# One 2 MB weight transfer sent as twelve: five of 1 to 6 rows and seven of 16 rows, rows eight apart

## The chip, the cores and the metric

One core of one Trainium2 chip runs the whole kernel. The metric is the device time of one execution in microseconds (us): the median of three runs of the kernel before was 1122.12 us (1120.21 to 1122.36). Lower is better.

## The reference, cut to what matters

One decoder layer over 256 positions with a width of 1024, all in 32-bit floats. A mixer (mLSTM heads and block attention) comes first, then a mixture of experts, then a gated per-layer embedding. The mixture of experts holds nearly all of the bytes:

```
for e in range(32):                       # every expert, for the tokens that chose it
    hu  = t @ w_gu[e] + b_gu[e]           # w_gu[e]: 1024 x 2048, 8 MB   ("up")
    act = glu * sigmoid(1.702 * glu) * (lin + 1)
    y  += gates[:, e:e+1] * (act @ w_dn[e] + b_dn[e])   # w_dn[e]: 1024 x 1024, 4 MB ("down")
```

32 experts of 12 MB each are 384 MB that are read from HBM exactly once.

## The kernel before, in words

**Tiling.** The experts are worked on two at a time, in 16 pairs. An expert's up matrix arrives in four transfers of 2 MB and its down matrix in two, so a pair is 12 transfers. A transfer fills one slot of a ring in SBUF: 128 partitions (called rows here) of 4096 floats, 16 KB contiguous in HBM for each row. The list `AT` names, for each position in the stream of transfers, which (pair, up or down, expert, part) it holds; one position (`PLE_AT`) holds the projection of the embedding instead. There are 193 positions. `SLOT_OF` says which ring slot a position uses. The last pair has an order of its own (`LAST_STREAM`): four up parts of its first expert, four of its second, two down parts of the first, two of the second. Its first up part is position 181.

**Queues.** SyncE issues every one of these transfers, in order, and each as one instruction on one hardware queue: `refill(ps, m)` waits until TensorE has finished with the slot's former content (`wait_released`) and calls `load_position(m)`, which issues the transfer at L490 with the slot's semaphore (`ring_full`), raised by 16 on landing. Two positions (`HALVED`: 11 and the last, 192) are sent in two or three transfers (L488, L500, L501). After the last position SyncE sends the two halves of the last gate matrix (L562, `in_w_ple_gate`), and then the output (L566). SyncE is some 35 us ahead of TensorE in the last third of the kernel.

**TensorE.** The program of TensorE is written out by hand. `up_chunk(e, c)` finds its position, waits for its slot (`wait_position`), and runs two `up_block`s, 16 matmuls in the trace (L1031), which sum up to 64 tokens' products with the up matrix in `hu`; `down_chunk` (L1061) does the same for the down matrix into `po`, and in the last step into `hu`. Between them stand the scatter of the former pair's result (L994), the bias (L1023), the transposes (L1038, L1051), and, for all but the last pair, the gather for the next pair (L986). The last pair starts at `up_chunk(0, 0)` of pair 15; at the end stand the final matmuls with the gate matrix (L1217) and the stores.

**Small loads early in the kernel.** SyncE also sends, at L468 to L473, `w_router` (128 rows of 1 KB into `arena`, in runs of 128 bytes), three biases (L470 twice, L471 once; each 32 rows of 4 KB, into partitions 0 to 31, 32 to 63 and 64 to 95 of `bias`), and then 1 MB into all 128 partitions (`negm_scratch`, L473). ScalarE's queue (q10) carries, at L1650 to L1662, eight transfers of one row, one of four rows, two of eight rows of one element, and at L1692 one of eight rows.

Of the kernel before, what the change touches and what calls it, by code (L numbers as in the profile page):

```python
# [22 lines left out]
P = 128  # L23
# [10 lines left out]
def hybrid_layer(nc, x, p, mix_norm_g, w_in, conv_w, conv_b, igate_b, fgate_b, mlstm_head_g, q_norm_g,  # L34
# [10 lines left out]
    PAIRS = E // 2  # L45
# [39 lines left out]
    AT = CHUNKS[:PLE_AT] + [None] + CHUNKS[PLE_AT:]  # L85
    HALVED = [RING, POSITIONS - 1]
    SLOT_OF = []
    for n in range(POSITIONS + FINALS):
        if n < RING:
            SLOT_OF.append(MOE_SLOT[n])  # L90
        else:
            idle = {s: max(i for i in range(n) if SLOT_OF[i] == s) for s in MOE_SLOT
                    if s != X_SLOT and (n <= PLE_AT or s != SLOT_OF[PLE_AT])}
            SLOT_OF.append(min(idle, key=idle.get))
    X3_SLOT = SLOT_OF[POSITIONS - 6]
    SPLIT = [MOE_SLOT.index(8), MOE_SLOT.index(X_SLOT)]
    assert X3_SLOT not in (SLOT_OF[PLE_AT], *SLOT_OF[POSITIONS:])

    ctx = ExitStack()
    with ctx:  # L100
# [3 lines left out]
        def sem(name):  # L104
            return ctx.enter_context(nc.semaphore(name))
# [100 lines left out]
        pT = pt_in[:].rearrange("p t n -> p (t n)").rearrange("p (k s) -> p k s", s=S)  # L206
        lin2 = ring[:, X3_SLOT, 0:TT * D].rearrange("p (t d) -> p t d", t=TT)
        y_junk = early[:, 2560:2560 + NB]
        x3T = ring[:, X3_SLOT, TT * D:TT * D + K * S].rearrange("p (k s) -> p k s", k=K)

# [87 lines left out]
        half_loaded = sem("half_loaded")  # L298
        quarter_loaded = sem("quarter_loaded")
        half_done = sem("half_done")  # L300
        part_loaded = [sem(f"part_loaded{i}") for i in range(len(SPLIT))]
        base_done = sem("base_done")
        xt_saved = sem("xt_saved")
# [46 lines left out]
        def wait_position(eng, ps, m):  # L350

            slot_m = SLOT_OF[m]
            in_pass = SLOT_OF[:POSITIONS].count(slot_m)
            loads = PRE_SLOT.count(slot_m) + SLOT_OF[:min(m + 1, POSITIONS)].count(slot_m)
            eng.wait_ge(ring_full[slot_m], ps * (16 * in_pass) + 16 * loads)
            if m in SPLIT:
                eng.wait_ge(part_loaded[SPLIT.index(m)], 16)

        def position(pair, kind, e, part):

            return AT.index((pair, kind, e, part))

        def wait_half(eng, ps, m):

            eng.wait_ge(half_loaded, ps * (16 * len(HALVED)) + 16 * (HALVED.index(m) + 1))
# [49 lines left out]
        def moe_slot(m):  # L415

            return arena[:, 0:4096] if SLOT_OF[m] == X_SLOT else ring[:, SLOT_OF[m], :]
# [25 lines left out]
        def _(sp):  # L443
# [33 lines left out]
            def load_position(m):  # L477

                dst = moe_slot(m)
                full = ring_full[SLOT_OF[m]]  # L480
                if AT[m] is None:
                    sp.dma_start(w_pp, w_pp_k).then_inc(full, 16)
                    return
                pair, kind, e, part = AT[m]
                expert = 2 * pair + e
                src = dn_src[expert, part, :, :] if kind else gu_src[expert, part, :, :]
                if m in HALVED:
                    sp.dma_start(dst[:, 0:2 * D], src[:, 0:2 * D]).then_inc(half_loaded, 16)  # L488
                else:
                    sp.dma_start(dst, src).then_inc(full, 16)  # L490

# [11 lines left out]
            def refill(ps, m):  # L503

                if m == RING:
                    sp.wait_ge(half_done, ps + 1)
                else:
                    wait_released(sp, ps, occupant(m))
                load_position(m)
                if m == RING:  # L510
                    wait_released(sp, ps, occupant(m))
                if m in HALVED:
                    load_second_half(m)
# [9 lines left out]
            for m in range(RING):  # L523
                if MOE_SLOT[m] in FREED:
                    sp.wait_ge(chunk_done, FREED[MOE_SLOT[m]])
                    load_position(m)
                elif MOE_SLOT[m] == CONST_SLOT:
                    sp.wait_ge(dmask_ready, H)
                    sp.wait_ge(ogg_ready, TT)
                    load_position(m)  # L530
                    sp.wait_ge(mscore_ps, H // 2)
                    load_columns(SPLIT[0], 2 * D, 4 * D, part_loaded[0])
                elif MOE_SLOT[m] == 7:
                    sp.wait_ge(hm_ready, 2)
                    load_position(m)
                    load_columns(SPLIT[1], 2 * D, 4 * D, part_loaded[1])
                elif MOE_SLOT[m] == 8:
                    load_columns(m, 0, 2 * D, ring_full[8])
                else:
                    sp.wait_ge(xs_ready, 2 * TT)  # L540
                    load_columns(m, 0, 2 * D, ring_full[X_SLOT])
# [109 lines left out]
        def _(pe):  # L651
# [367 lines left out]
            def up_bias(e, expert):  # L1019

                for b in range(2):
                    for n in range(HALVES):
                        mm(hu[n * SLOTS:(n + 1) * SLOTS, 2 * e + b, :], expert_rows(b, expert),  # L1023
                           bias[32 * b:32 * b + E, n * NB:(n + 1) * NB], start=False, stop=False, skip_group_check=True)

            def up_block(e, rows_of, w, k):

                for b in range(2):
                    for n in range(HALVES):
                        o = k % 2 * 2 * D + b * D + n * NB  # L1030
                        last = mm(hu[n * SLOTS:(n + 1) * SLOTS, 2 * e + b, :], rows_of[:, k, e * SLOTS:(e + 1) * SLOTS],  # L1031
                                  w[:, o:o + NB], start=(k == 0), stop=(k == K - 1), skip_group_check=True)
                return last
# [33 lines left out]
            with pe.Fori(0, npass) as ps:  # L1067
                for pair in range(PAIRS):
# [3 lines left out]
                    def up_chunk(e, c):  # L1072
                        m = position(pair, 0, e, c)
                        if m in HALVED:
                            wait_half(pe, ps, m)
                        wait_position(pe, ps, m)
                        w = moe_slot(m)
                        rows_of = xg if pair else xg0
                        last = up_block(e, rows_of, w, 2 * c)
                        if m == 0:  # L1080
                            last.then_inc(half_done, 1)
                        up_block(e, rows_of, w, 2 * c + 1).then_inc(chunk_done, 1)
                        if c == 2:
                            up_bias(e, 2 * pair + e)
# [25 lines left out]
                    if pair == 0:  # L1110
                        pe.wait_ge(y_done, ps * (QUADS * ROUNDS) + QUADS)
                    up_chunk(0, 0)

                    pe.wait_ge(xg_ready, ps * (2 * PAIRS) + gathers(pair))
                    if pair:
                        pe.wait_ge(out_s_ready, experts + 2 * pair)
                        pe.wait_ge(ghotT_ready, pairs + pair)
                        if pair == 1:
                            pe.wait_ge(gatesT_ready, ps + 1)
                        scatter(0, pair == 1)  # L1120
                    up_chunk(0, 1)
                    if pair:
                        pe.wait_ge(y_done, ps * (QUADS * ROUNDS) + (pair * QUADS + 2))
                        scatter(1, pair == 1)
                    up_chunk(0, 2)

                    if pair:
# [804 lines left out]
```

## Time and profile before

| | us |
|---|---|
| median of the runs | 1122.12 |
| lowest and highest of three | 1120.21, 1122.36 |
| the profiled execution's own time | 1122.49 |
| its span, first to last instruction | 1120.7 |
| TensorE busy in the span | 1073.8 (96%) |
| bytes moved | 431.89 MB, 385 GB/s over the span |

The span is the stretch between the first and the last instruction; 1.8 us lie around it. "DMA share" in a row is the mean busy share of the core's 16 DMA engines; it can read a little over 1, because packets overlap at their ends.

### The profile page before, as it was taken

Reading aid. Unit: us, or ns where it says so; the run is one execution under the profiler, and the core shown is the slowest. Engines: PE = TensorE matmul, PEld = TensorE weight load, DVE = VectorE, ACT = ScalarE, POOL = GpSimd, SP = SyncE. Lnnn points to the kernel's source line nnn. Section 1 sums busy time; section 2 is a strip of 40 time slices with the busy share of each in tenths; the row PEclk is TensorE's granted clock in tenths of the full one; section 3 lists DMA queues with packets and bytes.
Section 4 is the critical chain, followed back from the end, with each engine's and each line's share of the span. In section 5 each row is a group of like instructions: output and inputs, shape, how many; then the busy total and the mean of one; then the engine's idle time right before and its main releaser. Section 6 shows DMA issues by size and latency. Waiting matters only on the chain.

```text
span 1120.7 us, 12012 instructions
## 1 busy us (share of the span) xinstructions
PE 1073.8 (96%) x5133; PEld 454.0 (41%) x5133; DVE 257.5 (23%) x533; ACT 143.8 (13%) x280; POOL 16.4 (1%) x40
## 2 busy tenths in 40 slices
PE   8999999999999999999999999998989999999988
PEld 5476554434343434343434343333333344434234
DVE  3364333131212121212121212121212021212122
ACT  3234432000000000000000000000000100000021
POOL 1000200000000000000000000000000000000000
PEclk9999999999999999999999999999999999999999
DMA  9941579999999999999999999999999999999971
GB/s 349 348 170 75 225 309 390 428 373 418 426 430 428 427 428 426 429 427 427 427 427 429 427 427 427 427 429 426 429 427 425 428 429 427 427 428 427 427 324 37
DMA packets 42254, 431.89 MB, mean 385 GB/s; under 512 B 5992, under 2 KB 6512, under 8 KB 17112
## 3 DMA queue, kind: packets, MB, share of 16 engines
q1 hardware_dynamic: 42128, 431.07, 92.2%
q8 instruction: 41, 0.67, 0.2%
q14 instruction: 13, 0.11, 0.0%
q10 hardware_dynamic: 72, 0.04, 0.0%
HBM read 430.04 MB, written 1.06 MB: 385 GB/s over the span
## 4 chain that ended last, share of the span: by engine, by line
PE 73%; DMA 22%; ACT 2%; issue 2%; DVE 1%; ACTq 0%; DVEq 0%
PE hu L1031 28%; DMA ring<-in_w_gate_up 18%; PE po L1061 16%; PE aux L986 5%; PE hu L679 5%; DMA ring<-in_w_down 4%; PE aux L994 3%; PE hu L685 3%; PE hu L694 2%; PE hu L1023 2%; PE po L1038 1%; PE aux L1217 1%; PE hu L1061 1%; ACT arena L1842 1%; PE po L1217 1%
## 5 line engine op out<-in xcount | busy, mean ns | idle before, releaser
L1031 PE MATMUL hu<-ring,num_xg 128*64 128x512 f32 x1920 | 432.4, 596 | 11.1 <-DMA ring<-in_w_gate_up 11.1
L1031 PEld LDWEIGHTS hu<-ring,num_xg 128*64 128x64 f32 x1920 | 134.8, 137 | 286.9 <-issue 261.8
L1061 PE MATMUL po<-ring,arena 128*64 128x512 f32 x976 | 217.1, 595 | 23.2 <-ACT arena L1842 10.2
L1061 PEld LDWEIGHTS po<-ring,arena 128*64 128x64 f32 x976 | 73.9, 137 | 146.8 <-issue 136.3
L1547 DVE TENSOR_SCALAR arena<-hu 128x512 f32<-128x512 f32 x31 | 21.4, 692 | 439.4 <-PE hu L1031 439.4
L1523 DVE TENSOR_TENSOR arena<-arena,aux 128x512 f32<-128x512 f32 x58 | 37.3, 684 | 131.9 <-PE aux L994 131.9
L679 PE MATMUL hu<-ring 128*128 128x512 f32 x144 | 63.8, 596 | 0.0
L986 PEld LDWEIGHTS aux<-num_xg,big 128*128 128x128 f32 x512 | 58.4, 192 | 13.0 <-issue 13.0
L986 PE MATMUL aux<-num_xg,big 128*128 128x128 f32 x512 | 61.4, 278 | 0.0
L1838 ACT ACTIVATE hu<-arena 128x512 f32<-128x512 f32 x31 | 18.6, 601 | 251.5 <-DVE arena L1547 251.5
L1536 DVE TENSOR_SCALAR arena<-iota_s,posm,gates 128x128 f32<-128x128 f32 x64 | 17.9, 343 | 115.1 <-PE po L1061 112.2
L1854 ACT COPY arena<-po 128x512 f32<-128x512 f32 x16 | 9.4, 586 | 235.9 <-PE po L1051 235.9
L679 PEld LDWEIGHTS hu<-ring 128*128 128x128 f32 x144 | 26.6, 190 | 31.0 <-issue 30.7
L994 PE MATMUL aux<-num_xg,arena 64*128 64x512 f32 x124 | 35.0, 641 | 0.1
L1023 PE MATMUL hu<-bias,sel_part 32*64 32x512 f32 x256 | 34.8, 612 | 0.0
L994 PE MATMUL aux<-arena 64*128 64x512 f32 x124 | 31.9, 591 | 0.7 <-ACT arena L1846 0.7
L694 PE MATMUL hu<-ring 128*128 128x512 f32 x64 | 29.3, 599 | 0.3 <-ACT ring L1755 0.3
L685 PE MATMUL hu<-ring 128*128 128x256 f32 x128 | 29.5, 385 | 0.0
L1842 ACT COPY arena<-po 128x512 f32<-128x512 f32 x31 | 18.2, 586 | 88.0 <-PE po L1038 88.0
L1031 PE MATMUL hu<-ring,arena 128*64 128x512 f32 x128 | 28.3, 594 | 0.2 <-issue 0.2
L685 PEld LDWEIGHTS hu<-ring 128*128 128x128 f32 x128 | 23.7, 190 | 4.8 <-DVE ring L1340 1.0
L1846 ACT COPY num_xg<-po 128x512 f32<-128x512 f32 x16 | 9.4, 586 | 113.1 <-PE po L1061 113.1
(266 smaller groups left out, 592.7 us busy)
## 6 DMA issues: line engine op xcount, KB each, us to landing
ring<-in_w_gate_up SPq DMA_DIRECT2D x127, 2048.0 KB, 32.6
ring<-in_w_down SPq DMA_DIRECT2D x61, 2048.0 KB, 36.3
ring<-in_w_in SPq DMA_DIRECT2D x6, 2048.0 KB, 17.1
ring<-in_w_out SPq DMA_DIRECT2D x2, 2048.0 KB, 8.6
ring<-in_w_ple_gate SPq DMA_DIRECT2D x2, 2048.0 KB, 34.8
ring<-in_w_down SPq DMA_DIRECT2D x3, 1024.0 KB, 6.3
ring<-in_w_in SPq DMA_DIRECT2D x2, 1024.0 KB, 8.6
ring<-in_w_gate_up SPq DMA_DIRECT2D x2, 1024.0 KB, 8.7
```

Source lines behind the costliest of these rows:

```text
L679: last = mm(bank, hT[:, k, tt * P:(tt + 1) * P], slot(n, NB, K)[:, k, :], start=(k == 0), stop=(k == K - 1))
L685: last = mm(bank[:, 0:S], slot(n, NB, K)[:, k, ct * P:(ct + 1) * P], hT[:, k, :], start=(k == 0), stop=(k == K - 1))
L694: last = mm(hu[:, q, :], mixT[:, k, tt * P:(tt + 1) * P], slot(n, D, 4)[:, k % 4, b * NB:(b + 1) * NB], start=(k == 4), stop=(k == 3))
L986: last = mm(bank[:, (k % 4) * P:(k % 4 + 1) * P], h2[:, tt, k * P:(k + 1) * P], onehot[:, tt, :, :].rearrange("p e s -> p (e s)"), start=( ...
L994: return mm(bank, ghotT[r, e, tt * P:(tt + 1) * P], out_s[e][r, :], start=(e == 0), stop=(e == 1 and not more))
L1023: mm(hu[n * SLOTS:(n + 1) * SLOTS, 2 * e + b, :], expert_rows(b, expert), bias[32 * b:32 * b + E, n * NB:(n + 1) * NB], start=False, stop= ...
L1031: last = mm(hu[n * SLOTS:(n + 1) * SLOTS, 2 * e + b, :], rows_of[:, k, e * SLOTS:(e + 1) * SLOTS], w[:, o:o + NB], start=(k == 0), stop=(k ...
L1061: last = mm(bank[n * SLOTS:(n + 1) * SLOTS, :], actT[:, f, h * SLOTS:(h + 1) * SLOTS], w[:, o:o + NB], start=(h == 0 and f == 0), stop=(h ...
L1217: last = mm(fin_bank(q, lo, hi), x3T[:, k, tt * P:(tt + 1) * P], final_slot(k // 4, D, 4)[:, k % 4, n * NB + lo:n * NB + hi], start=(k == ...
L1523: v.tensor_tensor(quad(xt, q), quad(xt, q), banks[q], ALU.add).then_inc(y_done, 1)
L1547: v.tensor_scalar(glu, hu[:, 2 * e, :], LIMIT, None, ALU.min).then_inc(glu_ready, 1)
L1842: a.copy(gated(2 * pair + e), po[:, 1, :]).then_inc(actT_ready, 1)
```

## The change

The transfer of position 181 (first up part of the first expert of the last pair) is issued as twelve transfers that together carry the same 128 rows. The rows of every transfer stand eight apart. The rows 0, 8, ..., 120 go in five transfers of 1, 2, 3, 4 and 6 rows, each with its own semaphore. The rows j, j+8, ..., j+120 go in one transfer of 16 rows for each j from 1 to 7; six of them share a semaphore and the last one raises the slot's. Before `up_chunk` of that position waits for its slot, TensorE waits for the five semaphores and for the shared one.

```
+    ROWS_AT = AT.index((PAIRS - 1, 0, 0, 0))
+    ROW_GROUPS = [1, 2, 3, 4, 6]
...
+        rows_in = [sem(f"rows_in{i}") for i in range(len(ROW_GROUPS))]
+        eighths_in = sem("eighths_in")
...
                 if m in HALVED:
                     sp.dma_start(dst[:, 0:2 * D], src[:, 0:2 * D]).then_inc(half_loaded, 16)
+                elif m == ROWS_AT:
+                    first = 0
+                    for count, here in zip(ROW_GROUPS, rows_in):
+                        r = slice(first, first + 8 * (count - 1) + 1, 8)
+                        sp.dma_start(dst[r, :], src[r, :]).then_inc(here, 16)
+                        first += 8 * count
+                    for j in range(1, 7):
+                        sp.dma_start(dst[j:P:8, :], src[j:P:8, :]).then_inc(eighths_in, 16)
+                    sp.dma_start(dst[7:P:8, :], src[7:P:8, :]).then_inc(full, 16)
                 else:
                     sp.dma_start(dst, src).then_inc(full, 16)
...
                         if m in HALVED:
                             wait_half(pe, ps, m)
+                        if m == ROWS_AT:
+                            for here in rows_in:
+                                pe.wait_ge(here, ps * 16 + 16)
+                            pe.wait_ge(eighths_in, ps * 96 + 96)
                         wait_position(pe, ps, m)
```

## Rows read from the trace of the kernel before

**Rows 1.** The page: TensorE's busy time, and GB/s in 40 equal slices.
```profile
PE 1073.8 (96%) x5133; PEld 454.0 (41%) x5133; DVE 257.5 (23%) x533; ACT 143.8 (13%) x280; POOL 16.4 (1%) x40
...
GB/s 349 348 170 75 225 309 390 428 373 418 426 430 428 427 428 426 429 427 427 427 427 429 427 427 427 427 429 426 429 427 425 428 429 427 427 428 427 427 324 37
```

**Rows 2.** Busy time by stretch: start:end, length, engines' busy (count), clock, DMA share, GB/s.
```profile
900.00:950.00 50.00, 48.46 (x254) 20.31 (x255) 11.11 (x21) 3.58 (x7) 0.00 (x0) 1.00 1.01 427
...
1030.00:1069.60 39.60, 35.89 (x169) 11.48 (x168) 8.10 (x15) 2.37 (x4) 0.00 (x0) 1.00 1.00 426
1069.60:1084.00 14.40, 13.49 (x60) 4.46 (x60) 0.00 (x0) 1.26 (x3) 0.00 (x0) 1.00 0.99 403
```

**Rows 3.** The chain that ended last, from 1030 us: start, length, what.
```profile
1030.05 39.54 DMA ring<-in_w_down
...
1074.00 0.60 ACT num_xg L1842
...
1080.29 3.61 PE hu L1061 x16
```

**Rows 4.** TensorE in order of time, last pair: start, length, work, [idle before <- releaser].
```profile
1026.39 3.63 PE L1031 MATMUL hu<-ring,num_xg 128*64 128x512 f32 x16
...
1059.84 3.65 PE L1031 MATMUL hu<-ring,num_xg 128*64 128x512 f32 x16 [0.22 <-DMA ring<-in_w_gate_up]
1064.82 3.65 PE L1061 MATMUL po<-ring,arena 128*64 128x512 f32 x16 [1.33 <-DMA ring<-in_w_down]
```

**Rows 5.** Busy time by stretch, while the last weight transfer drains.
```profile
1083.00:1084.00 1.00, 0.87 (x6) 0.00 (x0) 0.00 (x0) 0.08 (x1) 0.00 (x0) 1.00 0.85 344
...
1086.00:1087.00 1.00, 1.00 (x8) 0.42 (x4) 1.00 (x3) 0.55 (x2) 0.00 (x0) 1.00 0.55 225
...
1088.00:1089.00 1.00, 0.93 (x7) 0.51 (x5) 0.78 (x4) 1.00 (x5) 0.00 (x0) 1.00 0.45 184
1089.00:1090.00 1.00, 0.83 (x2) 0.49 (x3) 1.00 (x6) 1.00 (x5) 0.00 (x0) 1.00 0.00 0
```

**Rows 6.** DMA queues of the whole kernel: packets, MB, share of 16 engines.
```profile
q8 instruction: 41, 0.67, 0.2%
...
q10 hardware_dynamic: 72, 0.04, 0.0%
```

**Rows 7.** SyncE's issue of position 181 and one near it, then 181's issue to landing.
```profile
989.48 34.03 SPq L490 DMA_DIRECT2D ring<-in_w_gate_up  x8
...
1041.43 0.43 SPq L500 DMA_DIRECT2D ring<-in_w_down  x1
...
ring<-in_w_gate_up SPq DMA_DIRECT2D x1, 2048.0 KB, 36.0
```

**Rows 8.** SyncE's early small loads: issues in order, then KB each and us to landing.
```profile
45.45 0.51 SPq L468 DMA_DIRECT2D arena<-in_w_router  x1
46.00 4.40 SPq L470 DMA_DIRECT2D bias<-in_b_gate_up  x2
50.44 0.42 SPq L471 DMA_DIRECT2D bias<-in_b_down  x1
50.91 0.42 SPq L473 DMA_DIRECT2D ring<-negm_scratch  x1
...
ring<-negm_scratch SPq DMA_DIRECT2D x1, 1024.0 KB, 7.5
arena<-in_w_router SPq DMA_DIRECT2D x1, 128.0 KB, 8.9
bias<-in_b_gate_up SPq DMA_DIRECT2D x1, 128.0 KB, 8.6
bias<-in_b_down SPq DMA_DIRECT2D x1, 128.0 KB, 5.6
```

**Rows 9.** Busy time by stretch, while the small loads of rows 8 move.
```profile
53.70:55.30 1.60, 1.60 (x5) 0.71 (x4) 0.00 (x0) 0.00 (x0) 0.00 (x0) 1.00 1.07 259
...
55.40:57.40 2.00, 2.00 (x6) 0.86 (x5) 0.00 (x0) 0.00 (x0) 0.00 (x0) 1.00 0.94 381
```

## The prediction, made before any run of the change

> **What bounds the kernel now.** I read the page first, then the stretches around the changed transfer, then the chain, then TensorE's order of time, because the change touches one transfer out of some 200 and can only count if that transfer's landing is on the path to the end. The page shows two full resources at once: TensorE is busy for 96% of the span, and from the tenth slice to the 38th the DMA engines move about 427 GB/s, slice after slice [rows 1]. A stretch of 50 us in that steady part has all 16 DMA engines busy (share 1.01) at 427 GB/s [rows 2]; a 2 MB transfer (2.097 MB) therefore takes 2.097 / 0.427 = 4.91 us of the stream. Which of the two is the limit in the last pair? Between 1030 and 1069.6 us TensorE is busy 35.89 of 39.60 us, so it idles 3.7 us, while the DMA share stays at 1.00 [rows 2]. In order of time TensorE's last waits are on transfers, and the chunks of 3.65 us start about 4.9 us apart (1059.84, 1064.82) [rows 4]. The chain says the same: it stands on a transfer of `in_w_down`, issued at 1030.05 and landed 39.54 us later, at 1069.59, and only from there on it is TensorE and short steps of other engines [rows 3]. So the end of the kernel follows the landing of the transfers one to one up to 1069.59, and position 181, which lies nine transfers ahead of that one in the same stream, shifts it by whatever it shifts the stream.
>
> **The sixteen engines are not in step.** When the last 2 MB drain, the share of busy DMA engines goes 0.85 at 1083 us, 0.55 at 1086, 0.45 at 1088 and 0.00 at 1089 [rows 5]: some engines are done six us before others. A transfer counts as landed only with its slowest engine, so the kernel runs at the pace of the last engines and the lead of the first is unused. The 41 fetches of instructions that share these engines [rows 6] are what I take for its source, though no row names the engine that a fetch used. In the normal shape each engine carries 128 / 16 = 8 rows of a transfer.
>
> **What is removed, added and moved.** One issue goes, twelve come, one position is carried in another shape, and TensorE gets six waits.
>
> *Issues.* A SyncE issue took 0.43 us at L500 [rows 7]; twelve are 5.2 us where one was 0.4. Position 181 was issued at 989.48 and landed 36.0 us later, at 1025.5 [rows 7], after queueing for seven transfers; 4.8 us more of issuing are hidden by the 30 us of queue ahead of it. Without that queue they would cost up to 4.8 us. Taken: 0. The next positions are issued behind it on SyncE, and have the same cover.
>
> *Waits on TensorE.* Six waits on semaphores, ahead of the weight loads and matmuls of `up_chunk(0, 0)`. No row shows the price of a wait that is already met; the nearest are the steps of 0.02 to 0.1 us between pieces of the chain, so 0.1 to 0.6 us for six. TensorE reaches this position at 1026.39 without idling [rows 4], 0.9 us after its landing, and it has 3.7 us of idle time in the 40 us behind it [rows 2]. Taken: 0.
>
> *Rows per engine.* How many engines does a short transfer use? ScalarE's queue carried eight transfers of one row, one of four and three of eight, 8 + 4 + 24 = 36 rows, and made 72 packets [rows 6]: 36 rows of data and 36 completions. Each row went whole, to an engine that completed it. So a transfer of n rows below 16 loads n engines with one row each. In the new shape each engine has seven rows from the seven transfers of 16, and between none and five more from the five short ones (none can have more than one from each). Most engines have 7, down from 8, at 4.91 / 8 = 0.61 us a row. If the late engines are among those, the stream gains 0.61 us: that is the most that the change can gain, whatever the lead of the others. If a late engine has 8 to 12 rows, the shift is 0 to +2.45 us. No row tells which engines the short transfers load. The Trainium skill does: "DMA: Bandwidth & Descriptors", section "Why a DMA increments its semaphore by 16 and not by 1", states that a short transfer runs on the lowest-numbered engines, by which the first has 12 rows, the next 11, 10 and 9, and the last ten have 7; the traces have no engine numbers to set it against.
>
> *The rate of a transfer that does not cover all partitions.* This is the term that decides. The trace has three such transfers of SyncE in a full queue: the biases, 32 rows of 4 KB each [rows 8]. The load in front of them landed at 45.45 + 8.9 = 54.35 us and the third at 50.44 + 5.6 = 56.04: 0.393 MB in 1.69 us, or 233 GB/s. The first landed at 46.00 + 8.6 = 54.6, so the last two, 0.262 MB, took 1.44 us: 182 GB/s. The transfer behind them, 1.049 MB into all 128 partitions, landed at 50.91 + 7.5 = 58.41: 2.37 us, 442 GB/s, in full pace again. Nor were the engines short of work: in the stretch of the biases the DMA share is 1.07 and yet only 259 GB/s move; just behind it 0.94 goes with 381 [rows 9]. The packets took about twice as long. The mean of 233 and 182 is half of 427 to within 3%: sixteen engines that write into a part of the partitions move half. The new transfers touch at most 16 partitions each, eight apart. If they run like the biases, 2 MB take 2 x 4.91 = 9.8 us, and everything behind them lands 4.9 us later (by 233 GB/s it is 9.0 us and +4.1; by 182 it is 11.5 and +6.6). From the other side, if spreading rows eight apart brings back the full rate, the term is 0. I take +4.9, since the biases are the only transfers of few rows in a full queue here.
>
> The Trainium skill bears on this: "SBUF — State Buffer", section "Door 1: The DMA port swizzle", says that a DMA's rate depends on how many of 16 ports its partitions reach, and that the port follows from bits 2 to 4 and bit 6 of the partition. By that rule 32 neighbours reach 8 ports, with which the half rate of rows 8 agrees, and 16 rows eight apart reach 8 as well; rows eight apart would gain nothing on it. No row here has rows eight apart.
>
> **The sum.** Removed 0, issues 0, waits 0, fewer rows on the late engines at most -0.6 (swallowed where the engines wait for one another), half rate +4.9: +4.9 us. Position 181 then lands near 1030.4 instead of 1025.5. TensorE stands idle for some 4 us at 1026.4, and from then on finds each transfer 4.9 us later; its 3.7 us of idle time do not help, since they are waits for the same stream. What is late next: at the end, ScalarE's step at 1074.00 is within 0.1 us of the transfer that it runs beside, and the last `down_chunk` (1080.29) starts at a time set by TensorE; both move with the stream, and so does the gate matrix. On the profiled execution's own 1122.49 us (span 1120.7 and 1.8 around it) that is 1127.4; the median of the runs lies 0.37 below it, so the forecast for the median is 1127.0.
>
> **Rivals.**
> - *Full rate, late engines relieved.* Rows eight apart use all of SBUF's width, the late engines carry 7 rows: -0.6, 1121.5. For it: the idle lead in rows 5, and no row with this spacing. Against: the half rate of rows 8. It is within 0.2%.
> - *Full rate, a late engine carries more.* If one of the late engines gets 9 to 12 rows: +0.6 to +2.45, 1122.7 to 1124.6. It decides as soon as one late engine is among those of the short transfers.
> - *Half rate and the rows pile up.* An engine with 12 rows at half rate needs 12 x 1.23 = 14.7 us, 9.8 more than now; or three engines meet in one place, since those ahead are already in the next transfer: +7 to +9.8, 1129 to 1132. Against: the engines with the most lead may be the ones with the most rows, and a lead of six us absorbs it.
> - *The change does not do what it says.* A short transfer might be spread over all engines; rows 6 speak against that. The time would be that of the half rate or of no change.
>
> **How the numbers follow.** Forecast (+3.3 to +7): 0.47. Full rate and relieved: 0.28. Full rate, one late engine loaded: 0.07, nearly all of it inside 0.2%. Half rate with a pile-up: 0.14. Something else that is faster: 0.04. What a measurement can tell from no change is about 0.2%, 2.2 us, so slower means above 1124.4 and faster below 1119.9. Slower: 0.47 + 0.14 + 0.01 = 0.62. Same: 0.28 + 0.06 = 0.34. Faster: 0.04. The likeliest case alone spans 1125.4 to 1129; the range for 8 in 10 has to take in the rival without any change, 1121.5 less half a us of spread, and most of the pile-up: 1120.9 to 1130.5.
>
> **What would show it.** In the changed kernel's profile, around 1015 to 1035 us: GB/s near 200 to 300 at a DMA share of 1.0 (right), or 427 throughout (wrong). TensorE's wait in front of the first chunk of the last pair: about 4 us (right), none (wrong). The last waits on transfers near 1064.5 and 1074.5 instead of 1059.6 and 1069.6. If the rate is full and those two come 0.6 us earlier, the relieved engines are the story. If the share falls more evenly in the last us of the draining gate matrix, the rows did shift between engines. The prediction is wrong if rows eight apart write at full pace, or if TensorE's idle stretch brings a slower granted clock than the 1.00 of rows 2, which no row shows.

## The result, and the profile after

The changed kernel takes 1131.93 us (median of four runs, 1131.61 to 1132.44) against 1121.99 for the kernel before in the same comparison: 9.9 us slower, a ratio of 1.0089 with a 95% interval of 1.0077 to 1.0101. The forecast was 1127.0, the range 1120.9 to 1130.5. The direction was right, the size was half of what came, and the time lies above the range.

The page of the changed kernel, TensorE's granted clock and the GB/s in 40 slices (the answer to rows 1):

```profile
PEclk9999999999999999999999999999999999997999
...
GB/s 349 357 155 85 244 301 400 430 370 430 427 427 427 429 427 428 426 427 430 427 426 428 428 428 428 427 428 428 427 428 426 427 427 427 428 391 301 426 319 37
```

From the 11th slice to the 35th no value differs from rows 1 by more than 3. Then 391 and 301 stand in place of 428 and 427. A slice is 28 us, so the loss is in one place. Busy time by stretch there (start:end, length, engines' busy, granted clock, DMA share, GB/s), first the changed kernel, then the kernel before:

```profile
1000.00:1015.00 15.00, 13.74 (x74) 5.15 (x71) 1.65 (x3) 1.19 (x2) 0.00 (x0) 1.00 1.03 399
1015.00:1020.00 5.00, 4.28 (x33) 3.10 (x33) 2.32 (x4) 0.58 (x1) 0.00 (x0) 1.00 0.98 213
1020.00:1025.00 5.00, 1.87 (x10) 0.48 (x6) 0.00 (x0) 0.00 (x0) 0.00 (x0) 0.91 1.03 226
1025.00:1030.00 5.00, 3.88 (x10) 1.24 (x12) 0.00 (x0) 0.00 (x0) 0.00 (x0) 0.50 1.04 226
1030.00:1035.00 5.00, 2.12 (x8) 0.38 (x4) 1.11 (x4) 0.58 (x1) 0.00 (x0) 0.84 0.93 216
1035.00:1040.00 5.00, 4.32 (x11) 1.42 (x13) 0.00 (x0) 0.00 (x0) 0.00 (x0) 0.50 0.98 419
```

```profile
1020.00:1025.00 5.00, 5.00 (x26) 2.03 (x24) 0.00 (x0) 0.00 (x0) 0.00 (x0) 1.00 1.00 426
1025.00:1030.00 5.00, 5.00 (x26) 1.78 (x22) 1.11 (x4) 0.59 (x1) 0.00 (x0) 1.00 1.02 433
```

From 1015 to 1035 us the engines are as busy as ever (share 0.93 to 1.04) and move 220 GB/s in the mean, 0.52 of 427. Twenty us at that rate lose 20 x 0.48 = 9.7 us, and the stretch ahead (399 in place of 427 over 15 us) another 1.0: 10.7 us in all. The half rate is there, as forecast; it lasts twice as long as forecast. The packets say the same. Outside this stretch a row of 16 KB takes 0.61 us (median) in both kernels; from 1016 to 1032 us in the changed one nine in ten of all such packets take more than 1.06 us, and the median is 1.1 to 1.3.

The chain that ended last, and TensorE in order of time, in the changed kernel (the answers to rows 3 and 4):

```profile
995.50 40.05 DMA ring<-in_w_gate_up
1035.54 0.14 issue
1035.68 6.35 PE hu L1044 x16
1042.03 0.02 issue
1042.05 37.28 DMA ring<-in_w_down
1079.33 0.04 issue
1079.37 3.65 PE po L1074 x16
```

```profile
1026.12 6.00 PE L1074 MATMUL po<-ring,arena 128*64 128x512 f32 x16 [4.25 <-DMA ring<-in_w_down]
1035.68 6.33 PE L1044 MATMUL hu<-ring,num_xg 128*64 128x512 f32 x16 [3.56 <-DMA ring<-in_w_gate_up]
...
1074.56 3.65 PE L1074 MATMUL po<-ring,arena 128*64 128x512 f32 x16 [0.63 <-DMA ring<-in_w_down]
1079.37 3.65 PE L1074 MATMUL po<-ring,arena 128*64 128x512 f32 x16 [1.16 <-DMA ring<-in_w_down]
```

TensorE waits twice, 4.25 us for the transfer ahead of the changed one (position 180) and 3.56 us for the changed one. The last transfer on the chain lands at 1079.33 in place of 1069.59 [rows 3], 9.7 us later, and the span grew by the same 1130.4 - 1120.7 = 9.7. The shift went through one to one. (The stream lost a little more, 11.0 us between the landings of positions 178 and 190, 69.8 us in place of 58.7; in this execution position 178 had landed 1.3 us early, at 1009.6 us where the kernel before has 1010.8.) What is new to me is the first of the two waits: position 180, an ordinary transfer issued before any of the twelve, took longer too. Issue to landing of position 180 in the changed kernel and, in the second fence, in the kernel before (KB each, us):

```profile
ring<-in_w_down SPq DMA_DIRECT2D x1, 2048.0 KB, 42.9
```

```profile
ring<-in_w_down SPq DMA_DIRECT2D x1, 2048.0 KB, 36.3
```

It was in flight 6.6 us longer. I read this so: the engines that were ahead had begun with the short rows while those behind still carried position 180.

The trace lets one check this reading. A transfer of 128 rows raises its semaphore sixteen times, once as each engine is done with its share, and the trace has the time of each of these sixteen landings. For position 180 of the kernel before they run from 1014.2 to 1020.6 us, so the engines are 6.4 us apart. In the changed kernel they run from 1012.7 to 1026.1: the first engine is done with position 180 more than 13 us before the last one. From the first landing of position 180 to the last landing of position 181, which is the stretch in which any engine can have the changed rows, the kernel before takes 11.3 us and the changed one 22.8, twice as long.

### The profile page after: what moved, and what is told of

Its sections match the earlier page's. It is cut to its first block, busy times and chain, and to the rows that moved or that the text cites. A ratio compares the mean times of both kernels' runs of the same rounds, so it can differ in the third digit from the quotient of the medians.

```text
span 1130.4 us, 12027 instructions
## 1 busy us (share of the span) xinstructions
PE 1078.0 (95%) x5133; PEld 454.6 (40%) x5133; DVE 257.5 (23%) x533; ACT 143.7 (13%) x280; POOL 16.3 (1%) x40
## 3 DMA queue, kind: packets, MB, share of 16 engines
HBM read 430.04 MB, written 1.06 MB: 381 GB/s over the span
## 4 chain that ended last, share of the span: by engine, by line
PE 73%; DMA 22%; ACT 2%; issue 1%; DVE 1%; SPq 1%; ACTq 0%; DVEq 0%
PE hu L1044 28%; DMA ring<-in_w_gate_up 18%; PE po L1074 15%; PE aux L999 5%; PE hu L692 5%; PE aux L1007 4%; DMA ring<-in_w_down 3%; PE hu L698 3%; PE hu L707 2%; PE hu L1036 2%; PE po L1051 1%; PE aux L1234 1%; PE hu L1074 1%; ACT arena L1859 1%; PE po L1234 1%
## 5 line engine op out<-in xcount | busy, mean ns | idle before, releaser
L1074 PE MATMUL po<-ring,arena 128*64 128x512 f32 x976 | 219.7, 600 | 27.1 <-ACT arena L1859 10.2
## 6 DMA issues: line engine op xcount, KB each, us to landing
ring<-in_w_down SPq DMA_DIRECT2D x61, 2048.0 KB, 36.3
```

The costliest lines, as they stand in the source:

```text
L1074: last = mm(bank[n * SLOTS:(n + 1) * SLOTS, :], actT[:, f, h * SLOTS:(h + 1) * SLOTS], w[:, o:o + NB], start=(h == 0 and f == 0), stop=(h ...
```

## The experiments

Each changes only the form in which one position is sent, 181 unless said otherwise. Two of them edit the changed kernel, as said there. The others edit the kernel before, with a list of pieces of rows and columns in place of the twelve transfers. The edit is this, with another list each time:

```
+    PIECES = [(slice(j, P, 8), slice(0, 4 * D)) for j in range(8)]
...
+                elif m == ROWS_AT:
+                    for i, (r, c) in enumerate(PIECES):
+                        sp.dma_start(dst[r, c], src[r, c]).then_inc(pieces_in if i + 1 < len(PIECES) else full, 16)
...
+                        if m == ROWS_AT:
+                            pe.wait_ge(pieces_in, (ps + 1) * (16 * (len(PIECES) - 1)))
```

**Place, load or count?** The list above: eight transfers of 16 rows, eight apart, with no short ones.

> Position 181 in eight transfers of 16 rows, eight apart: no short transfers, each DMA engine carries its usual 8 rows. Theory A (place: rows eight apart reach half of SBUF's ways in, and everything that moves while any engine carries such rows moves at half rate): as slow as the change or nearly, +8 to +11 us, with a stretch of about 20 us near 220 GB/s. Theory B (load: the loss comes from the engines that carry up to 12 rows): no loss, within 0.2% of before, 427 GB/s throughout. Theory C (count: each transfer below 128 rows has its own fixed cost): 8 of 12 transfers, +6.6.

Measured: 1133.10 us, ratio 1.0100 (1.0083 to 1.0116), +11 us, with every engine carrying its usual eight rows. Ten us of the stretch:

```profile
1015.00:1025.00 10.00, 7.83 (x52) 5.24 (x52) 3.94 (x6) 1.19 (x2) 0.00 (x0) 1.00 1.00 216
```

The short transfers and their uneven load are not the cause. Between the landings of positions 178 and 190 this run lost 10.9 us and the change 11.0. Theory B falls.

`PIECES = [(slice(0, P), slice(j * 512, (j + 1) * 512)) for j in range(8)]`, as many transfers, each of all rows:

> Position 181 in eight transfers, each of all 128 rows and 512 of the 4096 columns. Theory A (place): no loss, within 0.2% of before, 427 GB/s throughout, perhaps 0.1 to 0.3 us for runs of 2 KB in place of 16 KB. Theory C (a fixed cost for each transfer): about +6.6 us, as for eight transfers of rows.

Measured: 1122.91 us, ratio 1.0012 (0.9998 to 1.0025). The stretch is a little slower:

```profile
1015.00:1025.00 10.00, 9.28 (x60) 5.88 (x58) 3.96 (x6) 1.19 (x2) 0.00 (x0) 1.00 0.98 379
```

A packet of 2 KB takes 0.085 us here, where an eighth of a 16 KB row's 0.61 is 0.077. Between positions 178 and 190 the last landing lost 0.5 us; the last engine had been 1.6 us late at position 178 already, before anything of the change. The number of transfers is not the cause of the 10 us, and C falls.

`PIECES = [(slice(j, j + 64), slice(0, 4 * D)) for j in (0, 64)]`, two halves:

> Position 181 in two transfers: rows 0 to 63, then rows 64 to 127. Theory A in the Trainium skill's form (bit 6 of the partition picks one of two ways in per cluster, so 64 neighbours reach 8 of 16): a loss again, +4.9 to +10, though each transfer has 64 rows. If what counts is only that a transfer's rows are few (16 or 32), none: within 0.2% of before. By count, 2 of 12 transfers: +1.7.

Measured: 1134.57 us, ratio 1.0109 (1.0090 to 1.0127). Two transfers cost at least as much as twelve. It is not the smallness of a transfer either; 64 neighbours are as bad as 16 rows.

`PIECES = [(slice(j, P, 4), slice(0, 4 * D)) for j in range(4)]`, rows four apart:

Measured: 1121.94 us, ratio 1.0004 (0.9994 to 1.0014). No loss at all. Stretches in the run with rows four apart (first fence) and in the one with two halves (second), columns as above:

```profile
1015.00:1025.00 10.00, 9.28 (x52) 4.84 (x53) 1.99 (x4) 0.72 (x2) 0.00 (x0) 1.00 1.00 426
1025.00:1035.00 10.00, 10.00 (x46) 3.48 (x44) 2.36 (x6) 0.45 (x1) 0.00 (x0) 1.00 1.01 429
```

```profile
1015.00:1025.00 10.00, 8.12 (x54) 5.39 (x52) 3.96 (x6) 1.19 (x2) 0.00 (x0) 1.00 1.02 228
1025.00:1035.00 10.00, 5.99 (x16) 1.63 (x16) 0.86 (x4) 0.59 (x1) 0.00 (x0) 0.66 0.99 220
```

At the same DMA share, 426 and 429 GB/s for rows four apart stand against 228 and 220 for the halves. This is the pattern that the Trainium skill's rule gives ("SBUF — State Buffer", "Door 1: The DMA port swizzle"): 32 rows four apart reach all 16 ports, 64 or 32 neighbours and 16 rows eight apart reach 8. The runs agree with it in all four shapes; that of 32 neighbours is the next run.

**The four pieces again, with neighbours.** `PIECES = [(slice(j, j + 32), slice(0, 4 * D)) for j in range(0, P, 32)]`:

> Position 181 in four transfers of 32 neighbouring rows (the shape of the biases in the early stretch). Place theory, from the runs so far (rows four apart: no loss; 64 neighbours: +12.7; 16 rows eight apart: +11): 32 neighbours reach half of the ways in or fewer, +9 to +14 us. Count theory: the same four transfers as rows four apart, so 0.

Measured: 1133.85 us, ratio 1.0114 (1.0093 to 1.0134), and in the stretch:

```profile
1015.00:1025.00 10.00, 5.30 (x31) 2.72 (x29) 1.58 (x3) 0.58 (x1) 0.00 (x0) 0.90 0.98 206
```

The same count of transfers, bytes and rows as with rows four apart; only which rows go together differs, and that is worth 12 us.

**SBUF or HBM?** Rows four apart are also four times as far apart in HBM as neighbours. Two runs move the spacing to one side alone. For j from 0 to 3 they issue in effect:

```
     sp.dma_start(dst[j:P:4, :], src[32 * j:32 * j + 32, :])    # spread in SBUF only
     sp.dma_start(dst[32 * j:32 * j + 32, :], src[j:P:4, :])    # spread in HBM only
```

In both, the rows of this one up matrix come to stand in other partitions than the matmuls take them for. These two kernels so compute another result; their transfers, waits and matmuls are as many and as large as in the run with four pieces.

> Four transfers, each of 32 neighbouring rows of the matrix in HBM, written to 32 partitions four apart (the rows of one weight block come to stand in other partitions, so one up matrix is used in a wrong order; all else as before). If the place in SBUF decides: no loss, within 0.2% of before. If the place in HBM decides: as slow as 32 neighbouring rows on both sides, +9 to +14 us.

Measured: 1121.90 us, ratio 0.9997 (0.9987 to 1.0007).

> The other way round: rows four apart in HBM, written to 32 neighbouring partitions (again one up matrix in a wrong order). If the place in SBUF decides: +9 to +14 us. If the place in HBM decides: no loss.

Measured: 1133.72 us, ratio 1.0108 (1.0091 to 1.0125). The stretches of the two runs, in that order:

```profile
1015.00:1025.00 10.00, 9.28 (x62) 6.04 (x62) 3.74 (x6) 1.19 (x2) 0.00 (x0) 1.00 0.99 423
```

```profile
1015.00:1025.00 10.00, 7.34 (x49) 4.76 (x48) 3.45 (x6) 1.19 (x2) 0.00 (x0) 1.00 1.02 228
```

The partitions that are written decide, and where the rows come from does not.

**Why 10 us and not 4.9?** My prediction priced the bytes that are so cut. The changed kernel's trace suggested the length of the stretch in which any engine carries such rows: 6.4 us between the first and the last engine plus 4.9 us of their own, 11.3 us, which became 22.8. Two runs put the split at position 4, issued near 129 us, where the queue is full and the engines are close together: in the kernel before, the sixteen landings of position 4 lie within 0.6 us, those of position 181 within 6.4. The first is the changed kernel with `ROWS_AT = 4`, and so holds the change's own twelve transfers.

> The change's twelve transfers, but at position 4 (issued near 129 us) in place of 181: there the sixteen engines land within 0.6 us of each other, not within 6.5. Theory A1 (the half rate holds for the whole stretch in which any engine carries such rows: spread of the engines + 4.9 us): a stretch of about 2 x (4.9 + 0.6) = 11 us near 220 GB/s, and the transfer behind it lands 5 to 6 us later, not 11. Theory A2 (a loss of about 11 us for each transfer so cut, wherever it stands): a stretch of 20 us. The time at the end: within 0.3% of before, as TensorE reaches this slot only after 200 us.

The second, again an edit of the kernel before, holds eight transfers of 16 rows.

> Eight transfers of 16 rows, eight apart, at position 4, where the engines are in step and each carries 8 rows. Half rate for 8 rows: the sixteen engines land 4.9 to 5.5 us later than in the kernel before and again close together (under 2 us), with a stretch of 10 us near 215 GB/s. In the run with the change's twelve transfers there, the engines of 7 rows were about 5.6 us late and the last one, which I take for that of 12 rows, 9.3; if that was the uneven load, it is gone here. If the last is again 9 us late, the uneven load was not the cause.

Each ran once: 1123.91 us with the twelve and 1120.39 with the sixteens, both inside the scatter of the kernel before (1120.50 to 1124.61). The effect is read from the landings. The transfers in front of and behind position 4, start of issue and us to landing: kernel before, then twelve in step, then sixteens in step. For each, the two issues come first and the two landings below.

```profile
128.95 0.81 SPq L490 DMA_DIRECT2D ring<-in_w_gate_up  x2
130.99 0.33 SPq L490 DMA_DIRECT2D ring<-in_w_down  x1
...
ring<-in_w_gate_up SPq DMA_DIRECT2D x1, 2048.0 KB, 7.3
ring<-in_w_down SPq DMA_DIRECT2D x1, 2048.0 KB, 15.1
```

```profile
129.18 0.33 SPq L503 DMA_DIRECT2D ring<-in_w_gate_up  x1
137.42 0.51 SPq L503 DMA_DIRECT2D ring<-in_w_down  x1
...
ring<-in_w_gate_up SPq DMA_DIRECT2D x1, 2048.0 KB, 7.3
ring<-in_w_down SPq DMA_DIRECT2D x1, 2048.0 KB, 17.9
```

```profile
127.04 0.33 SPq L496 DMA_DIRECT2D ring<-in_w_gate_up  x1
132.56 0.50 SPq L496 DMA_DIRECT2D ring<-in_w_down  x1
...
ring<-in_w_gate_up SPq DMA_DIRECT2D x1, 2048.0 KB, 7.5
ring<-in_w_down SPq DMA_DIRECT2D x1, 2048.0 KB, 16.5
```

From one landing to the other, before: 146.1 - 136.3 = 9.8 us, two transfers at 4.9 (start of issue plus time to landing: 128.95 + 7.3 and 130.99 + 15.1). With sixteens in step: 149.1 - 134.5 = 14.5, that is +4.7 us, and 216 GB/s between 136 and 142 us in that run:

```profile
136.00:142.00 6.00, 6.00 (x33) 4.01 (x32) 1.02 (x2) 1.12 (x3) 0.00 (x0) 1.00 1.02 216
```

With the twelve in step: 155.3 - 136.5 = 18.8, +9.0 us. So the step of my sum is right where the engines are in step and evenly loaded: twice the time for the bytes. Of the sixteens, 4.7 us in step became 11 us out of step, by the same edit. The two places in the kernel may differ in more than the spread of the engines. But the stretch from the first landing of the transfer ahead to the last landing of the cut one nearly doubles in both, from 5.5 us to 10.4 at position 4 and from 11.3 to 23.3 at position 181, and that ties the price to it. Uneven load does count in step (9.0 against 4.7). The figure of my third rival, an engine with 12 rows that needs 9.8 us more, is near that. The landings fit it: of the sixteen of position 4, twelve come between 146.2 and 147.2 us and four more at 148.0, 149.1, 149.9 and 150.7, as they would if these four had 9, 10, 11 and 12 rows and the others 7 or 8. The semaphores of the five short transfers were raised by as many landings as they have rows (1, 2, 3, 4 and 6), after one raise at the issue. The trace has no engine numbers, so that the last landing is that of an engine with 12 rows is inferred. At position 181 it counts for nothing, as the even sixteens there are as slow as the change. The expectation of 5 to 6 us for the twelve in step was therefore wrong, and the one for the sixteens right.

**A quarter of the bytes.** `PIECES = [(slice(0, P), slice(0, 3 * D)), (slice(0, 64), slice(3 * D, 4 * D)), (slice(64, P), slice(3 * D, 4 * D))]`:

> Position 181: 3072 of the 4096 columns in one transfer of all 128 rows, the last 1024 in two transfers of 64 neighbouring rows. Only a quarter of the bytes goes in halves of the rows. By the bytes (my prediction's step: twice the time for the bytes that are so cut): a quarter of 4.9, +1.2 us. By the whole stretch (theory A1): the engines are 6.5 us apart, a quarter takes 1.2 us, so 7.7 us of stream take twice as long, +7.7 us.

Measured: 1126.31 us, ratio 1.0039 (1.0026 to 1.0053), +4.4 us by the ratio: 3.6 times the price by bytes (1.2), and well below the 7.7 of the whole stretch at half rate. The stretches:

```profile
1015.00:1025.00 10.00, 8.53 (x45) 3.90 (x43) 2.00 (x6) 1.17 (x2) 0.00 (x0) 1.00 1.03 299
1025.00:1035.00 10.00, 7.64 (x28) 2.62 (x30) 1.09 (x3) 0.00 (x0) 0.00 (x0) 0.83 0.99 395
```

The rate is 299, 0.70 of 427, where full-length splits gave 0.51. Between 1016 and 1024 us the packets of 16 KB, which belong to the whole transfers around this one, take 0.84 to 0.96 us in the median: more than 0.61 and less than the 1.2 of the change. My reading, which is not shown, is that with short pieces only some of the sixteen engines carry them at any moment, and so the others slow in part. Twenty us at 347 in place of 427 lose 3.8 us. The whole stretch counts, but with a weight; how the weight depends on the number of engines these runs don't tell.

**What the change is after, in a shape that is less dear.** First with columns: `PIECES` holds all rows of 3072 columns, then for the last 1024 columns sixteen transfers of 8 rows, four apart.

> What the change is after, without rows eight apart: 3072 columns in one transfer of all 128 rows, the last 1024 columns in sixteen transfers of 8 rows, four apart, which load the eight engines of lowest number alone (10 rows' worth for these, 6 for the others, from 8). If an engine's own pace is the limit: the late engines gain 2 x 0.61, and the last landings and the end come 1.2 us earlier (-0.1%). If the ways into SBUF are the limit (each partition's bytes must pass its own one, whichever engine brings them): nothing gained, 0, or a loss of up to 8 us by the stretch in which the first eight engines write where the others do.

Measured: 1126.16 us, ratio 1.0042 (1.0028 to 1.0057), slower by 4 to 5 us. Not all of that is the price of the shape. In the profiled execution the last engine is 2.0 us late at position 178 already (1012.9 us in place of 1010.8); between positions 178 and 189 the last landing lost 1.9 us more. Whether the first part belongs to this kernel or to chance stays open.

Then the change's short transfers, followed by rows that mostly are four apart. The edit is to the changed kernel, in place of its seven transfers of 16 rows (the wait on the shared semaphore goes from 96 to 48):

```
+                    sp.dma_start(dst[4:P:8, :], src[4:P:8, :]).then_inc(eighths_in, 16)
+                    for j in range(1, 3):
+                        sp.dma_start(dst[j:P:4, :], src[j:P:4, :]).then_inc(eighths_in, 16)
+                    sp.dma_start(dst[3:P:4, :], src[3:P:4, :]).then_inc(full, 16)
```

> The change's five short transfers (1, 2, 3, 4 and 6 rows, eight apart), then the rows 4, 12, ... in one transfer of 16, then the other 96 rows in three transfers of 32 rows, four apart, the shape that cost nothing. Each engine's load is that of the change (12, 11, 10, 9, 8, 8 and ten times 7 rows), a quarter of the rows is eight apart. Load theory: the change's +10. By the bytes: +1.2 (or +0.6 with the relief of the late engines). By the whole stretch, 6.5 + 1.2: up to +7.7.

Measured: 1125.46 us, ratio 1.0026 (1.0017 to 1.0035), +2.9 us. Its stretches:

```profile
1015.00:1025.00 10.00, 8.42 (x54) 5.13 (x54) 3.33 (x6) 1.19 (x2) 0.00 (x0) 1.00 0.98 275
1025.00:1035.00 10.00, 8.54 (x40) 2.83 (x38) 1.59 (x5) 0.59 (x1) 0.00 (x0) 1.00 1.01 429
```

Each engine's load is that of the change, and 7 of its 9.9 us are gone, because 96 of the 128 rows are now four apart. The load theory falls a second time. The remaining loss sits in the first ten us, at 275 GB/s, in which the 32 rows that are eight apart move. Neither run shows a gain from relieving the late engines. With at most 0.6 to 1.2 us to be had it could hide in the loss, so whether the relief works by itself stays open. (With the columns the last landing lost 1.9 us where the mean of the sixteen lost 3.1, but in the run by columns that relieves none it was 0.5 against 1.3.) No version here beats the kernel before.

## Why the prediction was right or wrong, point by point

- **What bounds the kernel.** Right. The shift of the stream (9.7 us at the last transfer of the chain) came out whole at the end (span +9.7).
- **The engines not in step.** Right. The source, only a guess there, has the traces for it: see the last section.
- **Issues and waits.** Right at 0. SyncE spent 3.29 + 3.72 + 0.59 = 7.6 us on the twelve issues, more than the 5.2 reckoned (SyncE in order of time, changed kernel):

```profile
988.40 3.29 SPq L497 DMA_DIRECT2D ring<-in_w_gate_up  x5
991.74 3.72 SPq L500 DMA_DIRECT2D ring<-in_w_gate_up  x6
995.50 0.59 SPq L501 DMA_DIRECT2D ring<-in_w_gate_up  x1
```

  The queue ahead hid them: in the run with rows four apart, four issues cost nothing (0.0 us between positions 178 and 190), and in the run by columns, eight cost 0.5 at the most.
- **Rows per engine.** That the short transfers load a few engines more fits the twelve in step (9.0 against 4.7 us, and landings that come later one by one). The gain of 0.6 was not seen: the change lost 11.0 us of stream, the even sixteens 10.9.
- **Half rate for a part of the partitions.** The mechanism was right: read from the biases in rows 8 and 9 as half of 427, it measured 220 of 427 here. I had put the full-rate rivals at 0.35 together, since no row had rows eight apart. The runs show that the partitions written together decide, on the SBUF side.
- **The size, +4.9.** This is the step that failed. The term "2 MB take 2 x 4.91 us, and everything behind them lands 4.9 us later" holds in step (4.7 measured) and was mis-sized where it was used: at position 181 it measured 9.7 us at the end of this execution and 11.0 in the stream, and 10.9 with the even sixteens. I had rows 5 in hand, which show the engines six us apart, and used them only for the gain of the relief. They also say that the engines ahead write the cut rows while the others still carry the ordinary transfer before, and the engines behind write them while the first are in the next. All of that ordinary traffic slows too: position 180 was in flight 6.6 us longer. The right term was the loss over a stretch of 6.4 + 4.9 = 11.3 us, which at half rate takes twice as long, and did: 22.8 us in the changed kernel, 22.6 to 23.8 in the runs with 16 rows eight apart, with 32 and with 64 neighbours, and 11.5 with rows four apart.
- **The rivals.** The pile-up had the time nearly right (+7 to +9.8; 9.9 came) at a chance of 0.14, with two mechanisms in it. The engine with more rows counts in step and is not the cause here, so as far as the figure 9.8 came from it, it was luck. "Those ahead are already in the next transfer" is the one that holds, though no row shows three engines meeting in one place. I had argued that the lead would absorb the trouble; it spreads it.
- **TensorE's clock.** Named only as what could make the prediction wrong. It did fall, and did not count: see the last section.

## What to carry to other kernels

When a transfer is cut, look at which partitions each piece writes, and set the pieces so that each is spread as a whole transfer is: 32 rows four apart cost nothing, while 64 or 32 neighbours or 16 rows eight apart halved the rate for everything in flight. Price such a cut by the time in which any DMA engine is busy with it, including the spread between the engines, and not by its own bytes. For short pieces that is an upper bound (4.4 us came of 7.7). A last transfer that drains over several us, as in rows 5, is the sign that the engines are apart and that such a cut will be dear.

## What the runs showed of the hardware that I had not expected

**DMA engines drift apart under a full queue.** At the end they finish over some six us [rows 5], though nearly all that they carried was equal transfers. In the kernel before the sixteen landings of one transfer lie 0.6 us apart near 140 us, 3.3 near 213, 4.9 near 700 and 6.4 near 1010. They come apart in steps, and the steps stand at the fetches of instructions. From 295 to 1070 us queue 8 has 30 of these packets of 16 KB. Around every one of them the sixteen landings of a transfer follow those of the transfer before later than by 4.89 us each, by 1.3 to 2.5 us over the sixteen together. Of the few other such steps over 0.6 us each stands at a packet of the second instruction queue, 14. The run with rows four apart shows the same. The prediction's guess at the source fits this; no run took the fetches away, so it rests on the coincidence. In the two runs where the last engine was 1.6 and 2.0 us late before the change began (eight transfers by columns, and the relief by columns), the spread there was 8.8 us.

**One cut transfer slows its neighbours in both directions of the queue.** An ordinary transfer that was issued first took 42.9 us to land in place of 36.3. Behind the cut one, the landings of position 182 run over 10.0 us in place of 6.4.

**TensorE's clock fell and the end did not feel it.** After an idle time of 4.25 us and again after one of 3.56, the granted clock is 0.50 (the lower level, 1.2 GHz, from 2.4) between 1025 and 1030 and between 1035 and 1040 us, and 16 matmuls take 6.00 and 6.33 us in place of 3.65. In the kernel before, whose longest wait in the last pair was 1.33 us [rows 4], the clock stays at 1.00. The two slow chunks cost 5 us of TensorE's time. Still TensorE, which had its waits for this slack, is back at the stream's pace by 1074.56, where it waits 0.63 us for a transfer again.
